# The first block's norm: three panels per layer multiplied before the norm's factor is known, and the first weight panel loaded ahead of x

## The chip, the cores and the metric

One NeuronCore of one Trainium2 chip runs the whole program. The metric is the device time of one execution in microseconds, lower is better. Times are medians of several runs; the profile is of one execution.

## The reference

Two blocks of two layers each work on a sequence of 512 tokens with 1024 features, in float32. The change touches the first block, whose layer begins like this:

```python
def rmsnorm(x, g):
    y = xf * lax.rsqrt(jnp.mean(xf * xf, axis=-1, keepdims=True) + EPS)
    return (y * g.astype(jnp.float32)).astype(x.dtype)

def hybrid_layer(x, g_mix, w_in, sinks, w_a, w_b, w_out, g_mlp, w_up, w_down):
    h = rmsnorm(x, g_mix)
    z = h @ w_in
    aq, ak, av, rq, rk, rv, rg, ga, gb = jnp.split(z, SPLIT_POINTS, axis=-1)
    aq = rope_half(aq.reshape(B, S, N_Q_HEADS, HEAD_DIM), pos)
    ak = rope_half(ak.reshape(B, S, N_KV_HEADS, HEAD_DIM), pos)
    ...
    ya = sliding_window_sink_attention(aq, ak, av, sinks) @ w_a
    rq = retention_rotation(rq.reshape(B, S, RET_HEADS, RET_QK_DIM), pos)
    ...
    x = x + mixed @ w_out
    h2 = rmsnorm(x, g_mlp)
    x = x + jnp.square(jax.nn.relu(h2 @ w_up)) @ w_down
```

The norm's factor is one number for each token, so it can be put on the products h @ w_in instead of on h: on q and k with the rotation, on v when it is copied.

## The kernel before

**Layout.** The stream x lies in SBUF as X, features on partitions: 8 slices (k = 0 to 7) of 128 partitions by 512 tokens. Every factor of a product is split into a high part and a rest (x_hi and x_lo, w_hi and w_lo), and each 128x128 by 128x512 step is three products: high by high, rest by high, high by rest.

**Weights.** They come as 274 panels of 1 MB in the order in which they are used. SyncE loads panel c into RAW[c % 2] when the panel two before has been split (lo_ready). ScalarE writes its high part with two copies (hi, L1212), GpSimd the rest with four subtractions (low_half, L345), one panel after the other. Most panels share two places, WH and WL, by parity. A panel of two column tiles is 48 products. TensorE waits for lo_ready before a panel.

**Engines.** Each engine runs its own list of instructions in order; what it needs from others it waits for by semaphores (the Steps helper). So the order in which each engine's code is written is the order of the work.

**Start of a first-block layer.** ScalarE squares the 8 slices (L1237), VectorE adds them (L1864). TensorE sums over the features with a matrix of ones (inverse_deviation, L645), ScalarE takes the root (L1489), VectorE the inverse (L1891), TensorE spreads it over the partitions into PSUM (L681), with filler products in between (keep_clock, L640). VectorE then scales slice by slice into a buffer of two places (L1912), ScalarE writes x_hi (L1232), VectorE x_lo (L1842), and gemm_first multiplies the first panel (q) slice by slice behind them (L515, L516, L557). Then come kv, the third panel (the other half of q), four transposes that turn v, and the first panel of rq. ScalarE reads each result from PSUM (L1228) and splits the next panels in between; VectorE rotates q and k (rope, L1847 to L1853: a shuffle and three operations, for units 0, 1, 4, 2, 3). Behind the first rq panel attention begins: scores (L711), with tiles of the next panels as fillers between its steps, the first of them of the second rq panel. VectorE's first step of attention comes behind all five rotations.

**At the start of the kernel** SyncE loads x in four parts, waits for the third, and then begins with the panels. ScalarE loads constants with const_dma, which waits until the load before has landed:

```python
if n_consts[0]:
    eng.wait_ge(const_loaded, 16 * n_consts[0])
eng.dma_start(dst, src).then_inc(const_loaded, 16)
```

ScalarE splits the first panel when the squares are through, and loads the rest of the constants and the rotary table in between.

**The end of a layer** is the feed-forward part, whose last group adds 8 tiles to X (L2113); ScalarE's squares for the next norm wait for these.

Of the kernel before, what the change touches and what calls it, by code (L numbers as in the profile page):

```python
# [225 lines left out]
def program(nc, stream, x_in, consts_in, rot_in, vec_in, wgate_in, pos_in, out, marks):  # L226
    ctx = ExitStack()
    with ctx:
# [21 lines left out]
        for p in range(2):  # L250
# [13 lines left out]
        x_loaded = [sem("x_loaded%d" % c) for c in range(4)]  # L264
        up_full, down_full, down_added = sem("up_full"), sem("down_full"), sem("down_added")
        sems = dict(pe=sem("pe_done"), act=sem("act_done"), dve=sem("dve_done"), const=const_loaded,
                    up_full=up_full, down_full=down_full, down_added=down_added, x0=x_loaded[0], x1=x_loaded[1], x2=x_loaded[2],
                    x3=x_loaded[3])
        up_read, hid_ready, hid_hi, hid_lo = sem("up_read"), sem("hid_ready"), sem("hid_hi"), sem("hid_lo")
        conv_begun, tap_added, gelu_done = sem("conv_begun"), sem("tap_added"), sem("gelu_done")  # L270
# [64 lines left out]
        def _(pool):  # L335
# [13 lines left out]
            first = 0  # L349
# [146 lines left out]
        def _(pe):  # L496
# [45 lines left out]
            def gemm_first(n, kt, ms, xh, xl, ready, name, read=None, high_ready=None, columns=slice(0, S)):  # L542

                s = n % 2
                pe.wait_ge(lo_ready, n + 3)
# [3 lines left out]
                for k in range(kt):  # L549
                    T.after((high_ready or ready)(k), own=False)  # L550
# [234 lines left out]
            def ffn(l, t, ff, groups, kt, base_t, base_d, base_h, h_ready, behind_panel=None, behind_tile=None):  # L785
# [149 lines left out]
            for l in range(DEPTH):  # L935
                w, t = at_a(l), "a"
                if l == 0:
# [16 lines left out]
                for _ in retention_tiles(0):  # L954
                    pass
                bank_reader[6] = (t, l, "v_read")

# [238 lines left out]
        def _(act):  # L1196
# [157 lines left out]
            def ffn(l, t, ff, groups, kt, base_t, base_d, base_h):  # L1354
# [96 lines left out]
                def next_panel(gc, gi, i):  # L1451
# [6 lines left out]
                    else:  # L1458
                        hi(ff + per * groups)
# [25 lines left out]
            def token_root(bank, ready, name):  # L1485

                A.after(ready)
                sums = PS[:, bank, 0:NB] if name[2] == "n2_root" else PS[:, bank, 0:S:P]
                A.done(act.activation(ST[:, 100:104], sums, ACT.Sqrt, scale=1.0 / D, bias=ST[:, 96:97]), *name)  # L1489

            def norm(t, l, which, squared, bank, second_panel, to_x=False):
# [3 lines left out]
                if (t, l, which) == ("a", 0, "n1"):  # L1495
                    const_dma(act, CT[:, 256:CW], consts_in[0, :, 256:CW], "consts_a")
                warm_root()
                if (t, l, which) == ("a", 0, "n1"):
                    hi(0)
# [8 lines left out]

            const_dma(act, CT[:, 0:256], consts_in[0, :, 0:256], "ident_ones")
            const_dma(act, VEC[:, 0, :], vec_in[0], "vec0")  # L1510
            for l in range(DEPTH):
                w, t = at_a(l), "a"
                if l:
                    A.after((t, l - 1, "roped", 12))
                    const_dma(act, ROT[:, :, :], rot_in[0], ("rot", l, 0))
                norm(t, l, "n1", norm_squares(t, l, "n1", lambda k: ("x_in", k // 2) if l == 0 else (t, l - 1, "ffn_out", k)), 4,
                     w["q"] + 1)
                if l == 0:
                    const_dma(act, ROT[:, :, :], rot_in[0], ("rot", l, 0))
# [906 lines left out]
```

## Time and profile before

| | us |
|---|---|
| median of 3 runs | 3351.71 |
| lowest and highest run | 3350.23, 3351.96 |
| span of the profiled execution, first to last instruction | 3348.5 |
| TensorE busy in it | 3304.7 |
| VectorE, ScalarE, GpSimd busy | 1541.0, 1358.3, 1459.1 |

The profiled execution has no run time of its own beside it: its span is 3348.5 us, and what lies around the span (the start and the end of the execution) makes up the difference of 3.2 us to the median of the runs. Times in the traces are counted from the span's start. PE is TensorE, PEld its weight loads, DVE VectorE, ACT ScalarE, POOL GpSimd, SP SyncE.

### The profile page before, as it was taken

The page shows a single profiled execution, that of the slowest core. Times are in us where ns is not written, and L with a number is a line of the kernel's source. Part 1 is how long each engine was busy: PE and PEld are TensorE (multiplying, and loading weights), DVE is VectorE, ACT ScalarE, POOL GpSimd, SP SyncE. Part 2 cuts the span into 40 slices and gives each one's busy share as a digit, 9 for nine tenths or more (in the row PEclk, how much of TensorE's full clock was granted, in tenths as well). Part 3 has the DMA queues.
Part 4 walks back from the last instruction along what each step waited for, and adds up shares of the span by engine and source line. Part 5 has one row for each costly group of instructions (what it writes and reads, how often), then busy time and mean ns, then how long its engine had stood idle before and what let it go on. Part 6 is the DMA issues. An engine that isn't in the chain of part 4 may idle for free. (4 is left out here: it accounts for less than half of the span.)

```text
span 3348.5 us, 45352 instructions
## 1 busy us (share of the span) xinstructions
PE 3304.7 (99%) x16700; PEld 2748.8 (82%) x16700; DVE 1541.0 (46%) x2469; ACT 1358.3 (41%) x1967; POOL 1459.1 (44%) x1098
## 2 busy tenths in 40 slices
PE   8999999999999999999999999999999999999998
PEld 6888888887788888888878888888887788888887
DVE  5523242225614432224973446544488625464445
ACT  4535232223635342223354453433443635443333
POOL 4334444444334454445433345445544333445453
PEclk9999999999999999999999999999999999999999
DMA  4222222222222222222221222222222121222221
GB/s 142 86 76 76 101 94 95 100 89 95 89 82 73 104 93 97 100 100 105 76 76 64 76 92 89 88 100 100 101 79 89 64 76 70 94 89 89 100 100 63
DMA packets 44013, 299.01 MB, mean 89 GB/s; under 512 B 4816, under 2 KB 5456, under 8 KB 8784
## 3 DMA queue, kind: packets, MB, share of 16 engines
q1 hardware_dynamic: 41696, 291.52, 24.5%
q10 hardware_dynamic: 2160, 5.33, 0.5%
q8 instruction: 107, 1.75, 0.2%
q14 instruction: 50, 0.41, 0.0%
HBM read 294.74 MB, written 2.10 MB: 89 GB/s over the span
## 5 line engine op out<-in xcount | busy, mean ns | idle before, releaser
L345 POOL TENSOR_TENSOR w_lo<-w_raw,w_hi 128x512 fp32r<-128x512 f32 x1032 | 1371.1, 1360 | 1802.7 <-ACT w_hi L1212 1802.7
L510 PE MATMUL ps<-x_hi,w_hi 128*128 128x512 f32 x2392 | 944.5, 395 | 5.2 <-DVE arena L2072 2.2
L512 PE MATMUL ps<-x_hi,w_lo 128*128 128x512 f32 x2392 | 931.8, 390 | 0.0
L511 PE MATMUL ps<-x_lo,w_hi 128*128 128x512 f32 x2392 | 931.0, 389 | 0.0
L1212 ACT ACTIVATE w_hi<-w_raw 128x1024 fp32r<-128x1024 f32 x516 | 515.9, 1049 | 468.8 <-PE ps L512 346.9
L510 PEld LDWEIGHTS ps<-x_hi,w_hi 128*128 128x128 f32 x2392 | 449.2, 188 | 106.7 <-issue 6.1
L512 PEld LDWEIGHTS ps<-x_hi,w_lo 128*128 128x128 f32 x2392 | 448.9, 188 | 94.9
L511 PEld LDWEIGHTS ps<-x_lo,w_hi 128*128 128x128 f32 x2392 | 449.3, 188 | 92.5 <-issue 2.2
L510 PE MATMUL ps<-y_hi,w_hi 128*128 128x512 f32 x1056 | 411.9, 390 | 2.2 <-issue 1.9
L512 PE MATMUL ps<-y_hi,w_lo 128*128 128x512 f32 x1056 | 410.9, 389 | 0.0
L511 PE MATMUL ps<-y_lo,w_hi 128*128 128x512 f32 x1056 | 410.8, 389 | 0.0
L2113 DVE TENSOR_TENSOR x<-x,ps 128x512 f32<-128x512 f32 x272 | 182.4, 686 | 253.9 <-PE ps L512 253.7
L2072 DVE SCALAR_TENSOR_TENSOR arena<-ps,vec,arena 128x511 f32<-128x511 f32 (+1 forms) x176 | 131.5, 749 | 300.3 <-ACT arena L1420 290.0
L510 PEld LDWEIGHTS ps<-y_hi,w_hi 128*128 128x128 f32 x1056 | 198.2, 188 | 45.3 <-issue 4.2
L511 PEld LDWEIGHTS ps<-y_lo,w_hi 128*128 128x128 f32 x1056 | 198.2, 188 | 41.4 <-issue 0.5
L512 PEld LDWEIGHTS ps<-y_hi,w_lo 128*128 128x128 f32 x1056 | 198.2, 188 | 41.2
L604 PE MATMUL ps<-w_hi,x_hi 128*128 128x256 f32 x768 | 222.2, 289 | 1.2 <-POOL w_lo L345 1.2
L1228 ACT ACTIVATE arena<-ps 128x512 f32<-128x512 f32 x136 | 81.3, 598 | 338.1 <-PE ps L512 287.5
L605 PE MATMUL ps<-w_hi,x_lo 128*128 128x256 f32 x768 | 217.2, 283 | 0.0
L606 PE MATMUL ps<-w_lo,x_hi 128*128 128x256 f32 x768 | 217.1, 283 | 0.0
L1420 ACT ACTIVATE arena<-ps,vec 128x512 f32<-128x512 f32 x88 | 68.4, 779 | 277.5 <-PE ps L512 277.5
L2083 DVE SCALAR_TENSOR_TENSOR arena<-ps,tmp 128x512 f32<-128x512 f32 x64 | 44.1, 691 | 238.5 <-PE ps L512 224.8
(259 smaller groups left out, 3967.1 us busy)
## 6 DMA issues: line engine op xcount, KB each, us to landing
w_raw<-stream SPq DMA_DIRECT2D x274, 1024.0 KB, 4.8
x<-x_t SPq DMA_DIRECT2D x4, 512.0 KB, 5.8
rotary<-rot ACTq DMA_DIRECT2D x4, 512.0 KB, 3.6
y_t<-x SPq DMA_DIRECT2D x8, 256.0 KB, 2.0
ct<-consts ACTq DMA_DIRECT2D x2, 770.0 KB, 5.0
arena<-pos ACTq DMA_DIRECT2D x2, 256.0 KB, 2.6
w_gate<-w_gate_in ACTq DMA_DIRECT2D x2, 256.0 KB, 4.1
vec<-vectors ACTq DMA_DIRECT2D x4, 116.0 KB, 2.1
```

Source lines behind the costliest of these rows:

```text
L345: ins = nc.gpsimd.tensor_tensor(low(c)[:, o:o + S], RAW[:, c % 2, o:o + S], high(c)[:, o:o + S].bitcast(F32), ALU.subtract)
L510: pe.matmul(ps, wh, xh, start=(k == 0), stop=False)
L511: pe.matmul(ps, wh, xl, start=False, stop=False)
L512: return pe.matmul(ps, wl, xh, start=False, stop=last)
L604: pe.matmul(ps, xh, wh, start=(k == 0), stop=False)
L605: pe.matmul(ps, xl, wh, start=False, stop=False)
L606: mm = pe.matmul(ps, xh, wl, start=False, stop=(k == KD - 1))
L1212: act.activation(wh[:, o:o + 2 * S], RAW[:, s, o:o + 2 * S], ACT.Copy)\
L1228: A.done(act.activation(dst, bank_of(*name), func, **kw), *(("read",) + name))
L1420: act.activation(AR[:, j, :], PS[:, j, :], ACT.Identity, scale=VEC[:, l % 2, bass.ds(tap, 1)], bias=VEC[:, l % 2, bass.ds(bias, 1)]).then_ ...
L2072: ins = dve.scalar_tensor_tensor(AR[:, j, tap:S], PS[:, j, 0:n], wv, AR[:, j, tap:S], ALU.mult, ALU.add)
L2113: dve.tensor_tensor(X[:, m, :], X[:, m, :], PS[:, 4 + m % 4, :], ALU.add).then_inc(down_added, 1)
```

## The change

In both layers of the first block the q, kv and third panels are multiplied with the stream times the gain alone. ScalarE writes its high part (u_hi) and VectorE its rest (u_lo) slice by slice; for the second layer this is done beside the last group of the feed-forward part before it, with squares and sums in between. TensorE runs the q panel first, then the sums over tokens (token_sums, four narrow products), then one kv tile, then spreads the inverse, then the second kv tile and the third panel. The factor is put on the rotary table (two multiplications of ROT by the spread inverse in PSUM) and on v (v_read, now four copies with a scale per token). Behind the third panel, which reports each slice that it has read (u_read), VectorE and ScalarE overwrite the stream with the normed one (scale_again on VectorE, split_hi on ScalarE), and the first rq panel follows slice by slice. VectorE's order is now: rotations 0, 1 and 4, scale_again, rotations 2 and 3. ScalarE's is: the reads, the split of the first rq panel, the eight h_hi, two reads, the four copies of v, and then the split of the second rq panel. The filler products and inverse_deviation go from these two norms.

At the start of the kernel the first panel is loaded ahead of x, its rest is reported to TensorE in quarters (first_low), and the second panel's load follows when the third part of x has landed. The gains' vector has a semaphore of its own; the other constants and the rotary table are loaded behind the squares. The next layer's rotary table is loaded behind attention, and the vector for the second block behind h2_lo. Banks 0 to 3 of PSUM are free for the next layer when the feed-forward part's up tiles have been read (up_out).

```diff
         def _(sp):
+            sp.dma_start(RAW[:, 0, :], stream[0:1, :, :].rearrange("o p n -> p (o n)")).then_inc(raw_full[0], 16)
             for c in range(4):
...
             sp.wait_ge(x_loaded[2], 16)
-            with sp.Fori(0, NPANELS // 2) as i:
+            sp.dma_start(RAW[:, 1, :], stream[1:2, :, :].rearrange("o p n -> p (o n)")).then_inc(raw_full[1], 16)
+            with sp.Fori(1, NPANELS // 2) as i:
...
-            first = 0
+            for q in range(4):
+                pool.wait_ge(hi_ready, q // 2 + 1)
+                o = q * S
+                ins = nc.gpsimd.tensor_tensor(low(0)[:, o:o + S], RAW[:, 0, o:o + S], high(0)[:, o:o + S].bitcast(F32),
+                                              ALU.subtract)
+                ins.then_inc(first_low if q < 3 else lo_ready, 1)
+            low_half(1, 0, 0)
+            first = 2
...
                 for k in range(kt):
+                    if n == 0 and k % 2 == 0:
+                        if k < 6:
+                            pe.wait_ge(first_low, k // 2 + 1)
+                        else:
+                            pe.wait_ge(lo_ready, 3)
...
+                    marks[(t, l, "up_out")] = ("up_read", base_t + 4 * groups)
                     for b in range(8):
-                        bank_reader[b] = (t, l, "ffn_out")
+                        bank_reader[b] = (t, l, "up_out" if b < 4 else "ffn_out")
...
+                u_ready = lambda k: (t, l, "u_lo", k)
+                gemm_first(w["q"], KD, 2, XH, XL, u_ready, lambda m: (t, l, "q", m), high_ready=lambda k: (t, l, "u_hi", k))
...
-                inverse_deviation(4, t, l, "n1")
-                h_ready = lambda k: (t, l, "h_lo", k)
-                gemm_first(w["q"], KD, 2, XH, XL, h_ready, lambda m: (t, l, "q", m), high_ready=lambda k: (t, l, "h_hi", k))
-                gemm(w["kv"], KD, 2, XH, XL, h_ready, lambda m: (t, l, "q", 4 + m))
-                T.after("consts_a", own=False)
-                gemm(w["q"] + 2, KD, 2, XH, XL, h_ready, lambda m: (t, l, "q", 2 + m))
+                token_sums(TMP[:, 2, :], 4, (t, l, "n1_acc", KD - 1), (t, l, "n1_ms"))
+                bank_reader[4] = (t, l, "n1_root")
+                keys = gemm_tiles(w["kv"], KD, 2, XH, XL, u_ready, lambda m: (t, l, "q", 4 + m))
+                run(keys)
+                spread(5, (t, l, "n1_inverse"), (t, l, "n1_spread"))
+                bank_reader[5] = (t, l, "n1_scaled", KD - 1)
+                for _ in keys:
+                    pass
+                gemm_first(w["q"] + 2, KD, 2, XH, XL, u_ready, lambda m: (t, l, "q", 2 + m), lambda k: (t, l, "u_read", k))
...
-                for _ in retention_tiles(0):
-                    pass
+                gemm_first(w["rq"], KD, 2, XH, XL, h_ready, lambda m: (t, l, "rqk", m), high_ready=lambda k: (t, l, "h_hi", k))
...
+            def entry(l):          # ScalarE
...
+                for k in range(KD):
+                    if l == 0 and k == 4:
+                        run(squared, 2)
+                        yield
+                    stream_hi(k)
+                    yield
+                    if l and k < 6:
+                        run(squared)
+                        yield
+                hi(at_a(l)["kv"])
+                yield
+                for _ in squared:
+                    pass
...
+                for _ in entries[l]:
+                    pass
+                if l == 0:
+                    const_dma(act, CT[:, 256:CW], consts_in[0, :, 256:CW], "consts_a")
                     const_dma(act, ROT[:, :, :], rot_in[0], ("rot", l, 0))
...
+                warm_root()
                 for m in range(2):
                     read((t, l, "q", m), AR[:, m, :])
+                token_root(4, (t, l, "n1_ms"), (t, l, "n1_root"))
                 hi(w["kv"] + 1)
                 read((t, l, "q", 4), AR[:, 4, :])
                 read((t, l, "q", 5), AR[:, 18, :])
                 hi(w["q"] + 3)
+                for k in range(KD):
+                    split_hi(XH[:, k, :], TMP[:, k % 2, :], [(t, l, "n1_scaled", k), (t, l, "u_read", k)], (t, l, "h_hi", k),
+                             own=False)
                 for m in range(2, 4):
                     read((t, l, "q", m), AR[:, m, :])
-                A.after((t, l, "v_tok"))
-                A.done(act.activation(AR[:, 5, :], PS[:, 6, :], ACT.Copy), t, l, "v_read")
+                for n in range(NB):
+                    A.after((t, l, "v_tok"), (t, l, "n1_inverse"))
+                    c = slice(n * P, (n + 1) * P)
+                    A.done(act.activation(AR[:, 5, c], PS[:, 6, c], ACT.Copy, scale=ST[:, 104 + n:105 + n]), t, l, "v_read")
...
+            def entry(l):          # VectorE
...
+                    V.done(dve.scalar_tensor_tensor(XL[:, k, :], X[:, k, :], VEC[:, l % 2, g:g + 1],
+                                                    XH[:, k, :].bitcast(F32), ALU.mult, ALU.subtract), t, l, "u_lo", k)
+                    if k and l:
+                        run(adding)
+                    yield
...
+                token_inverse(t, l, "n1")
+                for e in range(2):
+                    V.after((t, l, "n1_spread"), ("rot", l, 0))
+                    V.done(dve.tensor_tensor(ROT[:, e, :], ROT[:, e, :], PS[:, 5, :], ALU.mult))
+                for j in (0, 1, 4):
+                    rope(AR[:, j, :], SWAP_A, (t, l, "roped", j), [("read", t, l, "q", j)])
+                scale_again(t, l, VA["g_mix"])
+                for j in (2, 3):
+                    rope(AR[:, j, :], SWAP_A, (t, l, "roped", j), [("read", t, l, "q", j)])
```

The unchanged generator that follows ScalarE's v_read, and whose first step is the split that the prediction names:

```python
def retention_reads(p):
    hi(w["rq"] + p + 1)
    for m in range(2):
        read((t, l, "rqk", 2 * p + m), AR[:, 6 + 2 * p + m, :])
        yield
```

## Rows read from the trace of the kernel before

**Rows 1.** The page, part 1: busy time, share of the span, instructions.

```profile
PE 3304.7 (99%) x16700; PEld 2748.8 (82%) x16700; DVE 1541.0 (46%) x2469; ACT 1358.3 (41%) x1967; POOL 1459.1 (44%) x1098
```

**Rows 2.** Timeline of TensorE, second layer's start: start, us, engine, line, operation [idle before].

```profile
786.62 0.39 PE L512 MATMUL ps<-y_hi,w_lo 128*128 128x512 f32 x1
788.40 2.05 PE L645 MATMUL ps<-ct,tmp 128*128 128x128 f32 x16 [1.39 <-DVE tmp L1864]
...
791.21 1.16 PE L681 MATMUL ps<-ct,stats 128*128 128x128 f32 x8
...
793.96 0.47 PE L515 MATMUL ps<-x_hi,w_hi 128*128 128x512 f32 x1
```

**Rows 3.** Timeline of the kernel's start, all engines.

```profile
8.32 0.36 SPq L326 DMA_DIRECT2D w_raw<-stream  x1
...
12.70 1.28 ACT L1483 ACT_TABLE_LOAD   x1
...
12.85 3.65 PE L645 MATMUL ps<-ct,tmp 128*128 128x128 f32 x16 [12.85 <-DVE tmp L1864]
...
20.25 0.50 PE L515 MATMUL ps<-x_hi,w_hi 128*128 128x512 f32 x1
```

**Rows 4.** Timeline of ScalarE in the second layer's start.

```profile
806.04 1.29 ACT L1228 ACTIVATE arena<-ps 128x512 f32<-128x512 f32 x2 [1.93 <-PE ps L557]
...
817.17 0.60 ACT L1228 ACTIVATE arena<-ps 128x512 f32<-128x512 f32 x1 [4.84 <-PE ps L512]
...
829.24 2.00 ACT L1212 ACTIVATE w_hi<-w_raw 128x1024 fp32r<-128x1024 f32 x2
```

**Rows 5.** Timeline of TensorE where the first layer's second norm sums.

```profile
447.69 0.95 PE L632 MATMUL ps<-ct,tmp 128*128 128x1 f32 x8
```

**Rows 6.** Timeline of VectorE: the first sums, and the second layer's scaling and rotations.

```profile
8.82 3.88 DVE L1864 TENSOR_TENSOR tmp<-tmp 128x512 f32<-128x512 f32 x5 [0.74 <-ACT tmp L1237]
...
792.41 1.41 DVE L1912 SCALAR_TENSOR_TENSOR tmp<-x,vec,ps 128x512 f32<-128x512 f32 x2 [1.25 <-PE ps L681]
...
803.37 1.47 DVE L1842 TENSOR_TENSOR x_lo<-tmp,x_hi 128x512 fp32r<-128x512 f32 x2
...
812.32 1.66 DVE L1851 TENSOR_TENSOR arena<-arena,rotary 128x512 f32<-128x512 f32 x1
...
817.35 0.69 DVE L1851 TENSOR_TENSOR arena<-arena,rotary 128x512 f32<-128x512 f32 x1
```

**Rows 7.** Timeline of GpSimd in the second layer's start.

```profile
808.36 6.78 POOL L345 TENSOR_TENSOR w_lo<-w_raw,w_hi 128x512 fp32r<-128x512 f32 x4 [10.67 <-ACT w_hi L1212]
818.79 5.04 POOL L345 TENSOR_TENSOR w_lo<-w_raw,w_hi 128x512 fp32r<-128x512 f32 x4 [3.65 <-ACT w_hi L1212]
830.37 5.87 POOL L345 TENSOR_TENSOR w_lo<-w_raw,w_hi 128x512 fp32r<-128x512 f32 x4 [6.53 <-ACT w_hi L1212]
```

**Rows 8.** Timeline of TensorE where attention begins, first and second layer.

```profile
66.33 0.50 PE L510 MATMUL ps<-x_hi,w_hi 128*128 128x512 f32 x1
...
81.47 0.50 PE L510 MATMUL ps<-x_hi,w_hi 128*128 128x512 f32 x1 [1.40 <-POOL w_lo L345]
...
839.32 0.71 PE L711 MATMUL ps<-arena 64*128 64x128 f32 x8
839.96 0.50 PE L510 MATMUL ps<-x_hi,w_hi 128*128 128x512 f32 x1
...
854.40 0.50 PE L510 MATMUL ps<-x_hi,w_hi 128*128 128x512 f32 x1 [0.70 <-POOL w_lo L345]
```

**Rows 9.** Stretch behind the last product: window, sum, PE, PEld, DVE, ACT, POOL busy, PEclk, DMA.

```profile
3336.00:3338.00 2.00, 0.00 (x0) 0.00 (x0) 1.96 (x4) 1.38 (x2) 0.00 (x0) 0.85 0.00 0
```

**Rows 10.** A stretch of the first loads, same columns; the last is GB/s.

```profile
4.00:5.00 1.00, 0.00 (x0) 0.00 (x0) 0.00 (x0) 0.29 (x1) 0.00 (x0) 1.00 1.06 412
```

**Rows 11.** The page, part 6: DMA issues, KB each, median us to landing.

```profile
w_raw<-stream SPq DMA_DIRECT2D x274, 1024.0 KB, 4.8
...
ct<-consts ACTq DMA_DIRECT2D x2, 770.0 KB, 5.0
```

More of the change, by code:

```diff
@@ L544, in gemm_first @@
                 s = n % 2
[L545 removed]
+                if n:
+                    pe.wait_ge(lo_ready, n + 3)
                 banks = [next_bank(name(m)) for m in range(ms)]
@@ L952, in retention_tiles @@
                     return gemm_tiles(w["rq"] + p, KD, 2, XH, XL, h_ready, lambda m: (t, l, "rqk", 2 * p + m), halves)
-                for _ in retention_tiles(0):
-                    pass
+                gemm_first(w["rq"], KD, 2, XH, XL, h_ready, lambda m: (t, l, "rqk", m), high_ready=lambda k: (t, l, "h_hi", k))
                 bank_reader[6] = (t, l, "v_read")
+                T.after("consts_a", own=False)
                 def fillers():
@@ L1352, in mixer_gemms, with ffn @@
                 hi_own(t, l, w["ff"] + 1)
-            def ffn(l, t, ff, groups, kt, base_t, base_d, base_h):
+            def ffn(l, t, ff, groups, kt, base_t, base_d, base_h, beside=iter(())):
                 per = 2 + (2 if kt == 4 else 1)
@@ L1458, in next_panel @@
                     else:
+                        run(beside, 5)
                         hi(ff + per * groups)
@@ L1558, in _ @@
                 hi(w["wa"] + 1)
+                if l + 1 < DEPTH:
+                    A.after((t, l, "roped", 12))
+                    const_dma(act, ROT[:, :, :], rot_in[0], ("rot", l + 1, 0))
                 def rv_reads(h):
@@ L1859, in sums @@
             def sums(src, ready, name):
-                for k in range(1, KD if name[2] == "n2_acc" else KD - 1):
+                for k in range(1, KD - 1 if name[0] == "f" else KD):
                     a = src(0) if k == 1 else TMP[:, 2, :]
@@ L1891, in token_inverse, with scale_again @@
                 V.done(dve.reciprocal(ST[:, 104:108], ST[:, 100:104]), t, l, which + "_inverse")
+            def entry(l):
+                t = "a"
+                adding = square_sums(t, l, "n1")
+                for k in range(KD):
+                    g = VA["g_mix"] + k
+                    V.after((t, l, "u_hi", k), "vec%d" % l, own=False)
+                    V.done(dve.scalar_tensor_tensor(XL[:, k, :], X[:, k, :], VEC[:, l % 2, g:g + 1],
[3 more added lines that the diff above has]
+                    yield
+                for _ in adding:
+                    pass
+            def scale_again(t, l, gain):
+                for k in range(KD + 1):
+                    if k < KD:
+                        V.after(*[(t, l, "h_hi", k - 2), (t, l, "h_lo", k - 2)] if k >= 2 else [], own=False)
+                        V.done(dve.scalar_tensor_tensor(TMP[:, k % 2, :], X[:, k, :], VEC[:, l % 2, gain + k:gain + k + 1],
+                                                        PS[:, 5, :], ALU.mult, ALU.mult), t, l, "n1_scaled", k)
+                    if k:
+                        j = k - 1
+                        lo(XL[:, j, :], TMP[:, j % 2, :], XH[:, j, :], [(t, l, "h_hi", j)], (t, l, "h_lo", j), own=False)
             def norm(t, l, which, gain, to_x=False):
@@ L2145, in ffn @@
                     pass
+            entries = [entry(l) for l in range(DEPTH)]
             for l in range(DEPTH):
@@ L2150, in _ @@
                     marks[(t, l, "mask", b)] = marks.get("consts_a", ("const", 16))
-                if l == 0:
-                    run(square_sums(t, l, "n1"), KD)
-                V.after("vec%d" % l)
-                norm(t, l, "n1", VA["g_mix"])
+                for _ in entries[l]:
+                    pass
                 o = VA["sinks"]
@@ L2157, in _ @@
                 V.done(dve.tensor_scalar(ST[:, 16:24], VEC[:, l % 2, o:o + 8], -1.0, None, ALU.mult))
-                for j in (0, 1, 4, 2, 3):
-                    rope(AR[:, j, :], SWAP_A, (t, l, "roped", j), [("read", t, l, "q", j), ("rot", l, 0)])
+                token_inverse(t, l, "n1")
[7 more added lines that the diff above has]
+                    rope(AR[:, j, :], SWAP_A, (t, l, "roped", j), [("read", t, l, "q", j)])
                 def retention_ropes():
```

37 lines of the change are left out of this document (22 added, 15 removed).

## The prediction

> **What bounds the kernel.** I read the page first. TensorE is busy 3304.7 of the 3348.5 us of the span [rows 1], so what it does not have to wait for is 43.8 us in all, and only a change at one of its few stops, or one that takes work from it, can show. Next the timeline of TensorE where the second layer begins, since the first layer starts with the kernel and mixes two things. The last product of the layer before is issued at 786.62; behind it come the sums for the norm (788.40, after a wait of 1.39), the spreading of the inverse and filler products, and the first product of the layer's first panel waits until 793.96 [rows 2]. With its 0.23 (a tile of 24 products is 5.44 us [rows 4]) TensorE is free at 786.85; to 793.96 are 7.1 us. The timeline of the kernel's start shows the same with the loads in front: the first weight panel is asked for at 8.32, the sums begin at 12.85, the first product at 20.25 [rows 3]. These two heads are what the change works on. Then the timelines of VectorE, GpSimd and ScalarE in the second head, for what the rewritten stream costs; last TensorE's timeline where attention begins, for what is late next.
>
> **What the change removes (second layer, in the trace's own time).** The first three panels (q, kv, third panel) read the stream times its gain alone, written by ScalarE (u_hi) and VectorE (u_lo) behind the last additions of the layer before, so the first product can follow at 786.85. That work is hidden by down tiles that come 2.7 us apart (half a tile); in that time VectorE has an addition, a split and a sum, some 2.2 us by rows of 0.69 to 0.78 [rows 6]. Without that cover it would set the pace of the panel. The panel is two tiles, 10.9 us: end at 797.7. Before, its reader began at 806.04 [rows 4], some 0.2 behind the end: 8.1 us gained. Added on TensorE are the sums, 0.95 us as the second norm has them [rows 5], and the spreading, 1.16 [rows 2], between the kv tiles: the third panel, two panels of 10.9 behind the first, ends at 797.7 + 0.95 + 1.16 + 21.8 = 821.6 instead of 805.8 + 21.8 = 827.6, 6.0 gained.
>
> **What it moves.** The fourth panel (rq) needs the normed stream, which VectorE and ScalarE now write behind the third panel. The chain: spread visible at 797.7 + 0.95 + 5.4 + 1.16 = 805.2. Two scalings of the rotary table from PSUM, 0.7 each: 806.6. Three rotations: one alone is 3.0 us (a shuffle and three operations of 0.69 that start 0.73 apart, as at 817.35 [rows 6]); where GpSimd works, two of them take 1.66, so it is 4.95. GpSimd splits the third panel from about 800.7 for 5.0 (its row with no slow operation beside it [rows 7]) and the fourth from 812.5, so two rotations are free and the third is not: 817.8. The rewriting took from 792.41 to 804.84 with GpSimd in its first third; without that about 11.7, and ScalarE's last half is done 11.0 behind its start [rows 6]: 828.9, and 829.5 for VectorE. TensorE wants the last slice at 821.6 + 0.6 (transposes) + 10.4 = 832.6, so the rewriting is hidden by 3.1 us, and rq ends at 833.1. With the scores that follow (839.32 to 839.96 [rows 8]) TensorE is at its filler tile at 833.7, still 6.3 us early.
>
> **What is late next.** The panel behind it, the second of rq, is split by hi(w["rq"] + p + 1) on ScalarE. This stood right behind the read of the values, at 829.24 [rows 4], 10 us before it was needed. In the change, ScalarE's queue has the eight h_hi in front of it, then two reads (1.29), four part reads of the values (estimate 1.4, from 0.60 for the whole [rows 4]), and only then this panel; GpSimd starts 1.13 behind ScalarE (829.24 to 830.37) and took 5.87 with one slow operation of a rotation beside it, 6.78 with several [rows 7]; rotations 2 and 3 now run there, so 6.3. Sum: 828.9 + 1.3 + 1.4 + 1.1 + 6.3 = 839.0. The filler tile behind the scores began at 839.96. So of 6.3 us won, 1.0 is left, and TensorE stands for 5.3.
>
> That stop has a price of its own. TensorE's first sixteen records after the 12.85 us at the start took 3.65, the same sixteen at 788.40 took 2.05: the level of 1.2 GHz against 2.4, for 1.6 us of loss [rows 2, 3]. After the 1.40 stop at 81.47 nothing of the kind [rows 8]. At the end, TensorE has nothing from 3336 on, and the granted clock of the two microseconds that follow is 0.85, on its way from the upper level to the lower [rows 9]. 5.3 us is nearer to that side: I take 1.6, bounds 0 and 1.6. From the filler's start to the product that waits for the next panel it was 14.4 us (839.96 to 854.40) [rows 8], a chain through scores, exponentials and the next split, all behind the filler: 839.0 + 14.4 + 1.6 = 855.0 against 854.4. **Second layer: 0.6 us lost.**
>
> **First layer.** The first panel (1 MB, 2.5 us at 412 GB/s [rows 10]) goes ahead of x, so the third part of x, which had landed by 8.32 [rows 3], lands at 10.8, and the second panel, asked for then, at 15.8 (4.8 is the median landing [rows 11], and x is still on its way). The first product can start near 8.3 (panel landed 5.6, its halves done 8.0), 12 us earlier, and the first panel ends near 20.6. But ScalarE holds the other six squares behind the second panel's split: 15.8 + 2.0 = 17.8, then a square (18.4) and six steps that an addition paces, 0.78 alone (8.82: five in 3.88 [rows 6]) and up to 1.66 beside GpSimd; I take 0.9: sums ready at 23.9, ScalarE free at 23.0. Behind that it queues the constants and the rotary table, and const_dma waits for the one before: 0.36 to issue (as at 8.32) + 5.0 until the constants have landed [rows 11], 0.36, then the root's table (1.28 [rows 3]) and warm-up 1.5, reads 1.3, root and inverse 0.5: 32.0. Spread 33.2, scalings 34.6; GpSimd has two panels here, so the rotations take 4.95, 4.95 and 3.4: 47.9. Last h_hi 58.9, and by the same four terms as above (10.1) the panel is there at 69.0. TensorE is there at 33.2 + 5.4 (kv tile) + 10.9 (third panel) + 0.6 + 10.9 (rq) + 0.6 (scores) = 61.6 and stands 7.4. The filler began at 66.33 [rows 8]: 2.7 lost. With 14.4 + 1.6 the next panel's product comes at 85.0 against 81.47: **3.5 us lost**; the 12 us won at the start are eaten by the constants, the rotations and the late split.
>
> Other edits (two semaphores, banks freed by up_read, the moved loads of the rotary table and of the vectors, 0.36 of issue each beside a full TensorE) I cost at nothing: their queue, ScalarE's, has been waiting there. Bound: 0.3 each if it had not.
>
> **Sum.** 0.6 + 3.5 = 4.1 us slower: 3348.5 becomes 3352.6. The median of the runs, 3351.7, is 3.2 above that span: **3355.8 us**. Bounds of the doubtful terms: additions 0.78 or 1.66 (-0.7, +4.6), rotations all free or all slow (first layer -5.3 or +1.6, second -2 or +3.9), GpSimd 5.0 or 6.8 per layer (-1.3, +0.5), restart 0 (-1.6 per layer). They will not fall together.
>
> On the rotations the Trainium skill (SBUF — State Buffer, "SBUF: two separate sides") says that a vector operation with two SBUF inputs and a GpSimd one lock each other out for a whole instruction. By it a slow operation would be at worst 0.69 + 1.26 = 1.95 where the row has 1.66; some seven of them would make the sum 2.0 us worse, 3357.8. The row decides.
>
> **Rivals.** (a) The late panel is not late: the vector chain meets GpSimd less, and the split comes in time. Then rotations 2 and 3 set attention: they end some 6.0 behind the rewriting, 835.6 in the second layer and 65.6 in the first, where in the old order they were long done; VectorE's first step of attention, which waited for the scores (about 840.0 and 66.3 [rows 8]), then follows 4.4 and 0.7 us earlier. 5.1 us faster: 3346.6. For it: TensorE does reach the place early. Against: it needs 5 us off a chain whose every link has a row. (b) GpSimd and VectorE meet more than I laid out, in the additions and the rewriting too: price 4 to 6 us more, 3361; it decides from 2.6 more on. For it: 1.66 against 0.69 is seen wherever the two overlap [rows 6]. Against: GpSimd has only some 6 us a panel. (c) TensorE keeps its fast level through the two stops: 3.2 less, 3352.6. For it: no row shows a stop of five microseconds with work behind it. The Trainium skill (TensorE: Matmul & The Clock Gate, "What's actually happening") speaks against it: the slow level is the default, and only activity lifts it. The tail agrees.
>
> **How the numbers follow.** Under 0.2% (6.7 us) a measurement of this kernel hardly tells a change from none. Forecast 0.60 (own range 3351 to 3361, a fifth of it beyond 3358.4), (a) 0.15 (nearly half beyond 3345.0), (b) 0.15, (c) 0.10. Faster 0.08, same 0.67, slower 0.25. Range: from (a) to just beyond (b): 3346.5 to 3362.
>
> **What will show it.** First product of the first panel near 8.3, and right behind 786.85 in the second head; a wait of TensorE for w_lo of 5 to 7.4 us in either layer behind the first scores; in the first layer ScalarE standing some 5 us for the constants, and the spread near 32; rotations at 3.0 or 4.95; first filler records at the slow level. If the wait for w_lo is under 2 us, I am wrong towards (a); if the rotations and additions are slower than laid out, towards (b).

## The result and the profile after

The changed kernel takes 3361.48 us (median of 6 runs, 3360.70 to 3362.68) against 3351.70 (6 runs, 3350.23 to 3352.34): a ratio of 1.0031, with a 95% interval of 1.0020 to 1.0041. It is slower by 0.3%. The forecast was 3355.8, and a time within 0.2% of the kernel before was held the likeliest (0.67); it came out slower by more than that (0.25). The time lies 0.5 us inside the upper end of the range given. The span of the profiled execution is 3358.9 us against 3348.5, 10.4 more, where the sum had 4.1. The time of the changed kernel's profiled execution is 3360.7, some 1.8 above its span, as in every other run on record; of the 3.2 us between span and median before, the other 1.4 are that the profiled execution was one of the quicker ones. Two executions that ran far longer, one of the kernel before (12373.2) and one of e4 (14623.9), are left out of the ratios below.

The page's busy times, which answer to [rows 1], show that the loss is no added work of TensorE:

```profile
PE 3302.9 (98%) x16660; PEld 2748.5 (82%) x16660; DVE 1570.4 (47%) x2491; ACT 1371.3 (41%) x1990; POOL 1461.5 (44%) x1098
```

TensorE is 1.8 us less busy, and VectorE 29 us more. So TensorE stands 12.2 us longer than before. The view of TensorE's waits (line, releaser: us in all, times, longest) says for whom:

```profile
PE ps L521 <- POOL w_lo L349: 13.7, 4, 6.5
PE ps L526 <- ACT x_hi L1539: 8.8, 1, 8.8
PE ps L649 <- DVE tmp L1924: 3.7, 1, 3.7
```

The first is the late panel of the prediction, new in this size. The other two stand at the kernel's start in place of the single wait of 12.85 in [rows 3].

TensorE's timeline of both layers, for [rows 2], [rows 3] and [rows 8] (start, us, operation, idle before):

```profile
8.76 0.76 PE L526 MATMUL ps<-x_hi,w_hi 128*128 128x512 f32 x1 [8.76 <-ACT x_hi L1539]
...
26.42 1.83 PE L649 MATMUL ps<-ct,tmp 128*128 128x1 f32 x8 [3.69 <-DVE tmp L1924]
28.11 0.77 PE L521 MATMUL ps<-x_hi,w_hi 128*128 128x512 f32 x1
...
35.41 1.05 PE L698 MATMUL ps<-ct,stats 128*128 128x128 f32 x8
...
72.99 0.79 PE L521 MATMUL ps<-x_hi,w_hi 128*128 128x512 f32 x1 [6.45 <-POOL w_lo L349]
...
88.92 0.50 PE L521 MATMUL ps<-x_hi,w_hi 128*128 128x512 f32 x1 [0.70 <-POOL w_lo L349]
...
794.30 0.39 PE L526 MATMUL ps<-x_hi,w_hi 128*128 128x512 f32 x1
...
811.58 1.05 PE L698 MATMUL ps<-ct,stats 128*128 128x128 f32 x8
...
846.88 0.79 PE L521 MATMUL ps<-x_hi,w_hi 128*128 128x512 f32 x1 [5.87 <-POOL w_lo L349]
...
863.24 0.50 PE L521 MATMUL ps<-x_hi,w_hi 128*128 128x512 f32 x1 [0.70 <-POOL w_lo L349]
```

The heads are gone as intended: the first product follows at 8.76 instead of 20.25. But the filler tile behind the first scores comes at 72.99 and 846.88 with a stop of 6.45 and 5.87 us ahead of it, and its first record takes 0.79, where [rows 8] have 0.50 and no such stop. Behind the stop the granted clock is at its lower level (windows of the first layer: sum, busy of PE, PEld, DVE, ACT, POOL, PEclk, DMA share, GB/s):

```profile
66.00:70.00 4.00, 0.54 (x8) 0.35 (x6) 3.81 (x5) 2.61 (x4) 3.34 (x3) 0.92 0.12 34
70.00:73.00 3.00, 0.01 (x1) 0.01 (x1) 2.79 (x9) 0.73 (x1) 2.94 (x2) 0.50 0.13 12
73.00:76.00 3.00, 3.00 (x7) 2.42 (x8) 0.32 (x3) 2.74 (x10) 0.00 (x0) 0.50 0.85 304
76.00:80.00 4.00, 4.00 (x22) 2.98 (x22) 1.64 (x11) 0.42 (x2) 0.00 (x0) 0.97 0.40 156
```

The additions of the first layer's sums on VectorE's timeline, for [rows 6], six in 6.73 us where five had taken 3.88:

```profile
19.54 6.73 DVE L1924 TENSOR_TENSOR tmp<-tmp 128x512 f32<-128x512 f32 x6 [0.75 <-ACT tmp L1261]
```

The constants, the copies of v and the late panel itself, on ScalarE's and GpSimd's timelines, for [rows 4] and [rows 7]:

```profile
24.79 0.33 ACTq L286 DMA_DIRECT2D ct<-consts  x1
30.91 0.33 ACTq L286 DMA_DIRECT2D rotary<-rot  x1
...
63.83 1.81 ACT L1585 ACTIVATE arena<-ps,stats 128x128 f32<-128x128 f32 x4
65.53 1.99 ACT L1236 ACTIVATE w_hi<-w_raw 128x1024 fp32r<-128x1024 f32 x2
```

```profile
66.66 6.28 POOL L349 TENSOR_TENSOR w_lo<-w_raw,w_hi 128x512 fp32r<-128x512 f32 x4 [16.44 <-ACT w_hi L1236]
```

In the second layer ScalarE splits it at 839.42 and GpSimd at 840.55 for 6.27. Counted in that layer's own time (7.46 less), the split of ScalarE comes at 831.96 where [rows 4] have 829.24.

A yardstick for everything below is the first product of the second norm's sums, which stands at 447.69 in the first layer [rows 5] and at 1220.63 in the second. It cuts the span in three. Before they are 447.69, 772.94 and 2127.87 us long; the table has what each kernel's three parts are longer (+) or shorter (-), from its own rows of that product and its span, and its time.

| kernel | first layer | second layer | the rest | span | median of the runs |
|---|---|---|---|---|---|
| before | 0 | 0 | 0 | 3348.5 | 3351.7 |
| changed | +7.5 | +1.3 | +1.6 | 3358.9 | 3361.5 |
| e1_split_early | +3.2 | -3.4 | +2.2 | 3350.5 | 3352.0 |
| e2_clock_kept | +8.4 | +2.2 | +1.5 | 3360.6 | 3362.4 |
| e3_consts_early | +7.0 | +2.1 | +1.6 | 3359.2 | 3359.6 |
| e4_spread_first | +6.8 | -3.4 | +1.6 | 3353.4 | 3356.8 |
| e5_clock_short | +6.5 | -0.5 | +1.5 | 3356.1 | 3357.7 |
| e6_spread_consts | +0.6 | -1.9 | +1.5 | 3348.7 | 3349.7 |
| e7_three | +1.0 | -3.9 | +1.2 | 3346.8 | 3348.4 |
| e8_three_squares | -0.4 | -3.9 | +1.6 | 3345.7 | 3347.5 |
| e9_shift16 | +9.5 | +2.1 | +2.1 | 3362.2 | 3364.1 |
| e10_shift32 | +8.9 | +1.6 | +1.0 | 3360.0 | 3362.1 |

These parts are of one execution each. The runs of one kernel spread by 2 to 5 us (before 3350.2 to 3352.3, e1 3350.1 to 3354.3, e4 3354.6 to 3359.5), so a difference of 1 or 2 us between two rows of the table is not firm. "The rest" is the second layer's feed-forward part and the whole second block. All that the change touches there is the moment at which four banks of PSUM are handed on (up_read).

### The profile page after: what moved, and what is told of

The parts are those of the page before. It is cut to its first block and busy times, and to the rows that moved or that the text cites. A ratio compares the mean times of both kernels' runs of the same rounds, so it can differ in the third digit from the quotient of the medians.

```text
span 3358.9 us, 45338 instructions
## 1 busy us (share of the span) xinstructions
PE 3302.9 (98%) x16660; PEld 2748.5 (82%) x16660; DVE 1570.4 (47%) x2491; ACT 1371.3 (41%) x1990; POOL 1461.5 (44%) x1098
## 5 line engine op out<-in xcount | busy, mean ns | idle before, releaser
L521 PE MATMUL ps<-x_hi,w_hi 128*128 128x512 f32 x2328 | 922.3, 396 | 16.8 <-POOL w_lo L349 13.7
L523 PE MATMUL ps<-x_hi,w_lo 128*128 128x512 f32 x2328 | 908.7, 390 | 0.0
L522 PE MATMUL ps<-x_lo,w_hi 128*128 128x512 f32 x2328 | 908.2, 390 | 0.0
L521 PEld LDWEIGHTS ps<-x_hi,w_hi 128*128 128x128 f32 x2328 | 438.6, 188 | 116.6 <-POOL w_lo L349 15.0
L523 PEld LDWEIGHTS ps<-x_hi,w_lo 128*128 128x128 f32 x2328 | 438.1, 188 | 93.0
L522 PEld LDWEIGHTS ps<-x_lo,w_hi 128*128 128x128 f32 x2328 | 438.7, 188 | 90.2 <-issue 2.2
```

The source lines that it names most:

```text
L521: pe.matmul(ps, wh, xh, start=(k == 0), stop=False)
L522: pe.matmul(ps, wh, xl, start=False, stop=False)
L523: return pe.matmul(ps, wl, xh, start=False, stop=last)
```

## The experiments

All start from the changed kernel; the ratios are to the kernel before.

**e1_split_early: the late panel in time.** ScalarE splits the second rq panel between the fourth and the fifth slice of the rewriting instead of behind the reads.

```diff
                 for k in range(KD):
+                    if k == 4:
+                        hi(w["rq"] + 1)
                     split_hi(XH[:, k, :], ...)
...
                 def retention_reads(p):
-                    hi(w["rq"] + p + 1)
+                    if p:
+                        hi(w["rq"] + p + 1)
```

> ScalarE splits the second rq panel between the fourth and the fifth h_hi instead of behind the eight h_hi, the reads and the four copies of v; nothing else is changed. Theory (the late split is the cost): TensorE's two waits for w_lo behind the first scores, 6.45 and 5.87 us in the changed kernel, go below 1 us, and the slow restart behind them with them; what then sets attention are rotations 2 and 3, so that each layer gets some 4 to 4.5 us back: about 3352 to 3354 us. Rival (the rewritten stream as a whole is too much for VectorE, and attention's first vector step would come as late in any case): the wait moves from w_lo to the scores or the probabilities, and the time stays at 3359 to 3362.

Measured 3351.97 (11 runs), ratio 1.0002 (0.9992 to 1.0011): 9.5 us come back by one moved split, by the medians (8.4 by the spans). The wait for w_lo is gone from the place, and what is late next shows on TensorE's timeline (first and second layer):

```profile
72.75 0.80 PE L728 MATMUL ps<-arena 64*128 64x128 f32 x8 [2.28 <-DVE stats L2021]
...
842.00 1.09 PE L728 MATMUL ps<-arena 64*128 64x128 f32 x8 [2.27 <-DVE stats L2021]
843.02 0.80 PE L521 MATMUL ps<-x_hi,w_hi 128*128 128x512 f32 x1
843.62 0.63 PE L522 MATMUL ps<-x_lo,w_hi 128*128 128x512 f32 x1
```

VectorE's first step of attention (L2021) now comes late, behind rotations 2 and 3, which end at 71.3 in the first layer. That is the picture of rival (a). The slow restart was expected to go with the stop, and in the second layer it did not: behind the stop of 2.27 us the records take 0.63 to 0.80 and the granted clock is 0.50 from 843 to 846, where it is 1.00 behind the 2.28 us of the first layer. With the wait for w_lo gone the layers are 4.2 and 4.8 us better than in the changed kernel. So the late split is the largest cause, in both layers.

**e2_clock_kept and e5_clock_short: the price of the restart.** Idle products (a constant times a constant, into a free bank) run on TensorE between the scores and the filler tile; 40 of them, then 28.

```diff
                 scores(0)
+                if t == "a":
+                    keep_clock(7, 10)
                 run(fillers)
```

> The changed kernel with 20 filler products (128x128 by 128x256, ones times constants, results unused) on TensorE behind the first scores of each first-block attention, about 4.8 us that end before the late panel is there. Theory (the stop costs a restart at the lower clock): the granted clock stays at 1.00 there, the filler tile runs at 0.23 us a product from the start, and 1.5 to 1.9 us come back per layer: 3358 us. Rival (the restart is hidden, since the next wait is set by the exponentials and the next split): the filler tile is faster, but the wait for the panel after it grows by as much, 3361 us.

> As e2_clock_kept, with 28 idle products a layer instead of 40, which ran past the panel: its filler tile began at 75.33 where the changed kernel's began at 72.99. At the 0.22 us each of the row of e2_clock_kept they end near 73.0. The idle products write a constant times a constant into a bank that is free. Theory (the slow level behind the stop costs 1.4 us in each of two layers): first filler products at 0.39 to 0.50 instead of 0.63 to 0.79, the product behind the next panel near 87.5 instead of 88.92, and 3358.5 us. Rival (the records are slow, but the chain of exponentials behind them sets the time anyway): the product stays near 88.9 and the time within 1 us of 3361.5.

With 40 (the expectation speaks of 20) the time is 3362.39 (6 runs), ratio 1.0033 (1.0021 to 1.0045), no better. That says little, because the idle products ran past the panel: the filler began at 75.33 instead of 72.99. With 28 it is 3357.71 (11 runs), ratio 1.0019 (1.0010 to 1.0028). TensorE's timeline of e5_clock_short:

```profile
67.04 6.31 PE L657 MATMUL ps<-ct 128*128 128x256 f32 x28
73.59 0.50 PE L521 MATMUL ps<-x_hi,w_hi 128*128 128x512 f32 x1 [0.24 <-POOL w_lo L349]
...
88.03 0.50 PE L521 MATMUL ps<-x_hi,w_hi 128*128 128x512 f32 x1 [0.70 <-POOL w_lo L349]
```

From the filler to the product behind the next panel it is 14.44 us, exactly the 854.40 - 839.96 of [rows 8]; in the changed kernel it was 15.93 and 16.36. So here a stop of six us costs 1.5 and 1.9 us beyond itself. The second layer is 1.8 us better, the first only 0.9, since the panel was ready 0.6 us later here. That the restart is the clock's holds, for these two stops.

**e3_consts_early, e4_spread_first and e6_spread_consts: what holds the spreading in the first layer.** e3 asks for the constants before the second panel's split instead of behind the squares; e4 spreads the inverse ahead of both kv tiles instead of between them; e6 does both.

```diff
+                if l == 0:
+                    const_dma(act, CT[:, 256:CW], consts_in[0, :, 256:CW], "consts_a")
                 hi(at_a(l)["kv"])
...
                 if l == 0:
-                    const_dma(act, CT[:, 256:CW], consts_in[0, :, 256:CW], "consts_a")
                     const_dma(act, ROT...
```

```diff
-                run(keys)
                 spread(5, (t, l, "n1_inverse"), (t, l, "n1_spread"))
```

> The changed kernel with the large constants loaded ahead of the second panel's split instead of behind the squares, so that ScalarE does not stand 6 us for them before the root. Theory (the prediction's: the constants hold the spread in the first layer): the spread comes some 3 us earlier, 33 instead of 36.5, and the first layer's attention with it: 3358 us. Rival (TensorE is as late: it waits 3.7 us for the sums and then runs the kv tile at the lower clock, and gets to the spread at 35.4 by itself): the root is early and the spread not, at most 0.7 us: 3361 us.

> The changed kernel with the spread of the inverse ahead of the first kv tile instead of between the two. TensorE then stands for the root: some 1 us in the second layer, some 6.5 us in the first. Theory (the vector chain from the spread to the late split sets the time, and TensorE's own place in the queue does not): in the second layer the spread is 4.5 us earlier, and so are the late panel and the product behind it; in the first layer 0.6 us earlier, since the root itself is there at 34.8: together 4 to 5 us less, 3357 us. Rival (TensorE's work is the bound, and each stop of it counts): 1 + 6.5 us more, 3367 to 3369 us.

> The changed kernel with the constants asked for behind the last stream slice (as e3_consts_early) and with the spreading ahead of both kv tiles (as e4_spread_first). Theory (in the first layer two things hold the spreading, the constants and the kv tile at the slow level, and to take away one leaves the other): spread of the first layer near 29.5 instead of 35.4, its wait for the fourth panel under 2 us, first layer about 0.5 us behind that of the kernel before instead of 7.5, second layer as with the spreading first alone (3.4 us ahead), 3349 to 3351 us. Rival (the two gains of 0.4 and 0.7 us in the first layer merely add up, since the rotations or the reads of the first layer set it): first layer still 6 us behind, 3356 us.

Measured: e3 3359.63 (9 runs), ratio 1.0024 (1.0014 to 1.0034); e4 3356.84 (11 runs), 1.0018 (1.0009 to 1.0028); e6 3349.74 (11 runs), 0.9996 (0.9987 to 1.0005). The spreading in the three kernels, one row each of TensorE's timeline, to be read against the 35.41 of the changed kernel. In e3_consts_early:

```profile
35.99 1.05 PE L698 MATMUL ps<-ct,stats 128*128 128x128 f32 x8
```

In e4_spread_first:

```profile
34.69 2.07 PE L698 MATMUL ps<-ct,stats 128*128 128x128 f32 x8 [6.34 <-DVE stats L1950]
```

In e6_spread_consts:

```profile
29.11 2.07 PE L698 MATMUL ps<-ct,stats 128*128 128x128 f32 x8 [0.71 <-DVE stats L1951]
```

Two things hold it, almost to the same moment. The inverse waits for the constants (VectorE's reciprocal is at 34.60 in the changed kernel and at 28.80 in e3), and the spreading stands behind a kv tile that begins at 28.11 and runs at the lower clock after the stop for the sums (records of 0.63 instead of 0.39), until 35.4. The spreading ends at 36.5 in the changed kernel, at 37.0 and 36.8 with either edit alone, and at 31.2 with both: neither alone makes it earlier. The 0.4 or 0.7 us that the table has for either alone in the first layer come from elsewhere; both together give 6.8. In e3 the first three rotations met GpSimd less (11.1 us instead of 13.4), so the filler tile came 1.7 us earlier (71.31), and it lost 1.2 of that again to a longer restart: 17.18 us to the product behind the next panel. In e4 the clock stayed up behind a stop of 1.91, and the filler itself was 0.8 us later. In the second layer no constants are in the way, and e4 alone gives 4.8 us. There the panel was late by some 6 us, and with the spreading 4.5 us earlier it is late by 1.89. In this execution of e4 the clock then stays up. In e6, whose second layer has the same code and the same stop, it falls to 0.50, and the layer is 1.9 us ahead where 3.4 were expected. TensorE's timelines, e4 and then e6:

```profile
843.24 0.50 PE L521 MATMUL ps<-x_hi,w_hi 128*128 128x512 f32 x1 [1.89 <-POOL w_lo L349]
...
857.72 0.50 PE L521 MATMUL ps<-x_hi,w_hi 128*128 128x512 f32 x1 [0.70 <-POOL w_lo L349]
```

```profile
837.10 0.50 PE L521 MATMUL ps<-x_hi,w_hi 128*128 128x512 f32 x1 [1.89 <-POOL w_lo L349]
...
838.44 0.63 PE L523 MATMUL ps<-x_hi,w_lo 128*128 128x512 f32 x1
...
853.09 0.50 PE L521 MATMUL ps<-x_hi,w_hi 128*128 128x512 f32 x1 [0.67 <-POOL w_lo L349]
```

So the late split can be cured from either end, by moving it or by an earlier rewriting, but a stop of two us that is left may still cost 1.5 us more, or nothing.

**e7_three and e8_three_squares: all together.** e7 has the edits of e1, e3 and e4. e8 also does the six remaining squares of the first layer before the split of the second panel.

```diff
-                hi(at_a(l)["kv"])
-                yield
+                if l:
+                    hi(at_a(l)["kv"])
+                    yield
                 for _ in squared:
                     pass
+                if l == 0:
+                    hi(at_a(l)["kv"])
```

> The changed kernel with all three: the fourth panel's split ahead of the last four parts of the rewriting, constants early, spreading ahead of the kv tiles. Theory (with the split out of the way the chain from the spreading through the rotations to attention is what is left, and the earlier spreading shortens it by 5 to 6 us in both layers): first layer 0.5 to 1 us ahead of the kernel before, second layer 5 to 6 ahead, second block 2 behind, 3346 to 3348 us, faster than the kernel before by 0.1 to 0.2 %. Rival (rotations and scores bind once the split is early, whatever the spreading does): no better than the early split alone, 3351 to 3353 us.

> As e7_three, and in the first layer ScalarE does the six remaining squares before it splits the second panel. Theory (the sums of the first layer were late because the squares stood behind that split and GpSimd's subtraction slowed the additions): additions of 0.8 us instead of 1.12, sums near 23 instead of 26.4, spread near 25.5, the kv tile not before the panel's split at 27, first layer 2.5 to 3 us better than in e7_three, 3343 to 3345 us. Rival (the kv panel, now split later, is what is late): the same time as e7_three or up to 2 us more.

Measured: e7 3348.41 (11 runs), ratio 0.9991 (0.9982 to 1.0000); e8 3347.52 (11 runs), 0.9988 (0.9979 to 0.9997). e8 beats both kernels, the one before by 0.1% and, by the medians, the changed one by 0.4%. In e7 the first layer was 1.0 us behind instead of 0.5 to 1 ahead, and the second 3.9 ahead instead of 5 to 6: the early split stands in the middle of the rewriting, where VectorE waits for it (3.06 us idle ahead of its fifth x_lo in the first layer). The split itself stands 3.00 us on ScalarE for the last products of the third panel, at 54.26, because its panel takes the place of that one. So with an earlier rewriting this is no longer a free place for it. In the second layer e7 is 5.2 us better than the changed kernel, where e1 alone and e4 alone are 4.8: two cures of one stop do not add up.

In e8, expected at 3343 to 3345, the sums came when they should and the rest did not follow. VectorE's, GpSimd's, ScalarE's and TensorE's timelines of it:

```profile
17.03 0.69 DVE L1930 TENSOR_TENSOR tmp<-tmp 128x512 f32<-128x512 f32 x1
18.47 4.67 DVE L1930 TENSOR_TENSOR tmp<-tmp 128x512 f32<-128x512 f32 x6 [0.75 <-ACT tmp L1260]
...
27.43 0.18 DVE L1957 RECIPROCAL stats<-stats 128x4 f32<-128x4 f32 x1 [4.09 <-ACT stats L1513]
```

```profile
23.28 4.94 POOL L349 TENSOR_TENSOR w_lo<-w_raw,w_hi 128x512 fp32r<-128x512 f32 x4 [10.22 <-ACT w_hi L1235]
```

```profile
22.16 1.99 ACT L1235 ACTIVATE w_hi<-w_raw 128x1024 fp32r<-128x1024 f32 x2
24.17 1.28 ACT L1507 ACT_TABLE_LOAD   x1
```

```profile
23.28 1.02 PE L649 MATMUL ps<-ct,tmp 128*128 128x1 f32 x8 [1.76 <-DVE tmp L1930]
27.66 2.07 PE L698 MATMUL ps<-ct,stats 128*128 128x128 f32 x8 [3.36 <-DVE stats L1957]
```

The six additions take 4.67 us, 0.78 each, where the changed kernel has 6.73 beside GpSimd's subtraction. The one ahead of them takes 0.69 at 17.03, where the changed kernel's takes 1.80 at 16.99, beside a subtraction that ends at 18.79. The sums are ready at 23.28 instead of 26.42. But the split that was moved behind the squares now stands ahead of the root on ScalarE, and the spreading comes at 27.66, 1.3 earlier than in e7 instead of the 3.5 expected.

**e9_shift16 and e10_shift32: the rest of the span.** In the second block, whose code is the same, one place of VectorE's timeline differs. Of the kernel before, around the place:

```profile
2502.75 0.73 DVE L1847 STREAM_SHUFFLE scratch<-arena 128x512 f32<-128x512 f32 x1
2503.51 0.69 DVE L1849 TENSOR_TENSOR scratch<-scratch,rotary 128x512 f32<-128x512 f32 x1
2504.24 0.69 DVE L1851 TENSOR_TENSOR arena<-arena,rotary 128x512 f32<-128x512 f32 x1
2504.96 1.66 DVE L1853 TENSOR_TENSOR arena<-arena,scratch 128x512 f32<-128x512 f32 x1
```

Of the changed kernel:

```profile
2512.02 0.73 DVE L1907 STREAM_SHUFFLE scratch<-arena 128x512 f32<-128x512 f32 x1 [0.37 <-issue]
2512.78 0.69 DVE L1909 TENSOR_TENSOR scratch<-scratch,rotary 128x512 f32<-128x512 f32 x1
2513.51 1.67 DVE L1911 TENSOR_TENSOR arena<-arena,rotary 128x512 f32<-128x512 f32 x1
2515.22 1.66 DVE L1913 TENSOR_TENSOR arena<-arena,scratch 128x512 f32<-128x512 f32 x1
```

VectorE stands 0.37 us for nothing that the profile shows, and behind it two operations meet GpSimd's subtraction instead of one: 1.67 instead of 0.69. The kernel before has the same stop ahead of other shuffles, at 120.60 and 1591.79. To see whether it belongs to the place in the program, one small instruction of the first layer (the negated sinks) is done 17 or 33 times:

```diff
-                V.done(dve.tensor_scalar(ST[:, 16:24], VEC[:, l % 2, o:o + 8], -1.0, None, ALU.mult))
+                for i in range(17 if l == 0 else 1):
+                    if i:
+                        V.after((t, l, "again", i - 1))
+                    V.done(dve.tensor_scalar(ST[:, 16:24], ...), t, l, "again", i)
```

> The changed kernel with one small VectorE instruction of the first layer (the negated sinks, 0.17 us) done 17 times instead of once, where VectorE stands 8 us for the inverse anyway. Theory (VectorE stands for 0.37 us at certain places of its program, whatever it works on; in the changed kernel such a place falls ahead of a rotation of the second block at 2512.02, and pushes that rotation's products beside GpSimd's subtraction): with 16 more instructions ahead of it the place moves to 16 or more instructions earlier, the wait at 2512 goes, the multiplications there take 0.69 and 1.66 instead of 1.67 and 1.66, and the part behind the second norm of the second layer, 2129.5 us, becomes 0.5 to 1.5 us shorter; the first block is as it was. 3360 to 3361 us. Rival (the 0.37 us belongs to the data or to the time, a transfer or a semaphore, not to the place in the program): it stands at the same rotation, and the part stays within 0.2 us of 2129.5.

> As e9_shift16 with 32 more instead of 16; they take some 6.4 of the 8 us. Theory (the place in the program decides): the 0.37 us wait has moved again, to 32 or more instructions ahead of the rotation at 2512.02, and the part behind the second norm of the second layer is 2128 to 2129.5 us. Rival (data or time decide): it stands at the same rotation, as in the changed kernel, and the part is 2129.5 us.

Measured 3364.10 (5 runs), ratio 1.0037 (1.0023 to 1.0051), and 3362.11 (6 runs), 1.0031 (1.0018 to 1.0044). The stop is gone from the place in both, and the operations there take 0.69 and 1.67 as in the kernel before. In the changed kernel and in all of e1 to e8 it stands ahead of this same shuffle, at times from 2498.8 to 2513.7; so the place in the program decides, and not data or time. It was expected to move to an earlier place, and no trace shows where it went. But the rest of the span became 2130.0 and 2128.8 us, 0.5 more and 0.6 less than in the changed kernel; the second is as expected, the first is not, nor is e9's time: with the shift, other vector operations of the second block meet GpSimd, such as one at 1741 for which TensorE stands 0.63 in e9 and 0.81 in e10. So the cause of the 1.6 us is open. Without the stop the part was once longer and once shorter, and that it is made of such meetings with GpSimd was read from the traces, not shown by a run. Part of it may be the trace of the kernel before, whose execution was 1.4 us under its median. (The first layers of both kernels are 1.5 to 2 us worse than the changed kernel's; in e9 1.3 of it is a longer restart, 17.21 us from the filler to the product.)

## Why the prediction was wrong

The direction of the sum was right, its size was not: 4.1 us slower in the span against 10.4. The 6.3 us between them are 4.0 in the first layer (3.5 forecast, 7.46 measured), 0.7 in the second (0.6 and 1.34) and 1.6 in the rest (0 and 1.6).

**The late panel: right, and the main cause.** Stops of 5 to 7.4 us for w_lo were forecast; they are 6.45 and 5.87, and moving the split alone gave 9.5 us back (e1). **The second layer's steps: right.** In its own time the spread is visible at 805.2 (forecast 805.2), ScalarE splits at 832.0 (forecast 828.9 + 1.3 + 1.4 = 831.6), the filler follows at 839.4 (839.0) and the product at 855.8 (855.0). The four copies of v took 1.81 instead of the 1.4 estimated. **The restart: right.** 1.6 was taken, 1.5 and 1.9 came; e5_clock_short takes it away. Rival (c) is out: the rows show the granted clock at 0.50, the 1.2 GHz level, behind the stop of 6.45 us. The Trainium skill (TensorE: Matmul & The Clock Gate, "What's actually happening") calls the slow level the default; these two stops agree with it.

**The step that failed is the first layer's sum, "3.5 us lost".** The chain was the right one, and four of its terms were too small. ScalarE was through with the squares at 24.8 instead of 23.0: it stood 1.06 us behind the split, for an addition that took 1.80 beside GpSimd, and the six additions behind it took 1.12 each where 0.9 was taken between the bounds 0.78 and 1.66 (e8 shows both the cause and the size: 0.69 and 0.78 without GpSimd). The constants took 6.1 us from issue to issue, not 5.4: 0.8 more. The spreading waited behind the kv tile at the lower clock, a second path that the sum had not followed: 0.5. And the four terms behind the last h_hi took 10.66 instead of 10.1. That is 3.65 of 4.0; 0.3 lies in root and reads. What is worse than the sizes, the wait for the constants was one of two bars of nearly equal height: the spreading would have stood there anyway (e3, e4 and e6). One of the bounds was also summed wrongly: three free rotations of 3.05 against the 13.3 taken are -4.2, not -5.3; the forecast does not hang on it.

**The rest: not in the sum.** The prediction has no term for it, and it came out at 1.6; its cause stays open, and whether the "other edits", taken at nothing, or the shifted program made it is not shown. **Rival (b)** has the right number, 3361, by luck: its mechanism gave the additions, 1.8 us of the 4 to 6 that it priced. The rotations and the rewriting went as laid out (13.4 us for three rotations against 13.3), and what brought the time there is the constants, the second path, the copies of v and the rest. **Rival (a)** is what e1 makes of the kernel, and it was then not faster than before, because the first layer still lost 3.2 us and the rest 2.2.

## What to carry to other kernels

When work is moved behind an engine's queue, look at what stood behind it there: the weight split that was ten us early became six late, and moving that one line was worth 9.5 us. Where two paths end at nearly the same moment, an experiment on either shows almost nothing; take both away before calling either harmless. And a sum over one chain needs a second look at the engine that has its own work in between, at the clock that it then has.

## What the hardware showed beyond that

- A stop of 5.8 to 6.5 us of TensorE cost more than itself in the traces here, and not the same each time: from the filler to the product behind the next panel it was 14.44 us with the clock up, 15.93 and 16.36 in the changed kernel, and 17.18 in e3_consts_early after a stop of 5.91. After a stop of 1.89 us the same stretch took 14.48 in e4 (granted clock 1.00) and 15.99 in e6 (down to 0.50), and the stops of 2.28 and 2.27 us in e1 also went either way. That this makes part of the spread between runs of one kernel is likely, not shown.
- VectorE stands 0.37 us at places that move with the program (120.60 and 1591.79 before, 2512.02 after, none of these in e9 and e10). The Trainium skill (Runtime: NRT & Kernel Launch, "Terms") says that each engine's instruction memory is refilled in blocks; no run here shows whether that is what it is.
- Four copies of 128 columns from PSUM with a scale took ScalarE 1.81 us, where one copy of 512 columns without a scale takes 0.60.
